# Moving three quarters of the modulations into the prompt's attention, latent pages on 32 partitions by 4 keys, the prompt's final norm between the last expert rows

## What was changed

- `modulation_rows` keeps the first of the four sets: 6 strips, three to a round, two rounds. The other 18 strips are made inside the prompt's attention in nine rounds of two strips. Each strip has one weight buffer; the load for a round is issued when the products of the round before are done. The products of round r stand in TensorE's program of pass r // 2 + 1 behind query tile 3 of the first or the second head, the sums in VectorE's. For this the attention's loop over passes is written out in every engine's program.
- A latent page (128 keys of 256 + 32 numbers) came as 128 rows on 128 partitions; now a page lies on 32 partitions with four consecutive keys in each, and the four pages of a group lie under one another.
- The final norm is no stage any more: the prompt's four tiles are normed at set slots of the last expert tiles, and the samples' tile behind the last slot.

```diff
         with nc.sbuf_tensor("cT", [P, DC, DB + 1], F32) as cT:
             setup(nc, a, sbuf, sem, bank, x, ident, cT, stat)
             modulation_rows(nc, a, sbuf, sem, bank, cT, mod_rows)
-
-        kept = ExitStack()
-        latent = mla(nc, a, o, sbuf, sem, bank, x, ident, mod, mod_rows, stat, rstd, junk, tiles, kept)
+            latent = mla(nc, a, o, sbuf, sem, bank, x, ident, mod, mod_rows, stat, rstd, junk, tiles, kept, cT)
...
-        renew_semaphores()
-        final_norm(nc, a, o, sbuf, sem, x, stat, rstd, junk, tiles)
...
-    STRIPS = 4
-    ROUNDS = 4 * 6 // STRIPS
+    STRIPS = 3
+    ROUNDS = 6 // STRIPS
...
             load(1)
-            for r in range(2, ROUNDS):
-                sp.wait_ge(S_ps, r - 1)
-                load(r)
...
                 if u == U // 2 + 1 and not last:
                     prep[name](eng, 2 * i + 2, 0)
+                prep["beside"](name, i, u)
             body(i, amid)
         prep[name](eng, 0, 0)
-        with eng.Fori(0, rounds - 1) as i:
-            run(i, False)
-        run(rounds - 1, True)
+        for i in range(rounds):
+            run(i, i == rounds - 1)
...
+    STRIPS, COLS = 2, 512
+    per = 3 * D // COLS
+    ROUNDS = 3 * per // STRIPS
+    N = DB + 1
+    mw = [sbuf(s, f"md_w{j}", [P, DC, COLS]) for j in range(STRIPS)]
...
+    PE_AT = {(r // 2 + 1, 3 + 4 * (r % 2)): r for r in range(ROUNDS)}
+    DVE_AT = {(r // 2 + 1 + r % 2, 5 - 4 * (r % 2)): r for r in range(ROUNDS)}
+
+    def modulation_products(r):
+        pe = nc.tensor
+        for j in range(STRIPS):
+            pe.wait_ge(md_in[j], 16 * (r + 1))
+        pe.wait_ge(S_mrow, STRIPS * r)
+        for c in range(DC):
+            for j in range(STRIPS):
+                last = pe.matmul(bank[1][strip(j), :], cT[:, c, :], mw[j][:, c, :], start=(c == 0), stop=(c == DC - 1))
+        last.then_inc(S_mps, 1)
+
+    def modulation_sums(r):
+        dve = nc.vector
+        dve.wait_ge(S_mps, r + 1)
+        dve.wait_ge(S_mvec[r % 2], vectors(r))
+        if r >= 2:
+            dve.wait_ge(S_mst[r % 2], 16 * STRIPS * (r // 2))
+        for j in range(STRIPS):
+            nc.vector.tensor_tensor(rows[strip(j), r % 2, :], bank[1][strip(j), :], bias[strip(j), r % 2, :], ALU.add).then_inc(S_mrow, 1)
...
+            load(0)
+            load_vectors(0)
+            load_vectors(1)
+            for r in range(ROUNDS):
+                if r + 1 < ROUNDS:
+                    sp.wait_ge(S_mps, r + 1)
+                    load(r + 1)
+                sp.wait_ge(S_mrow, STRIPS * (r + 1))
...
+                for j in range(STRIPS):
+                    ls, n = divmod(STRIPS * r + j, per)
+                    sp.dma_start(mod_rows[:, 1 + ls, n * COLS:(n + 1) * COLS], rows[strip(j), r % 2, :]).then_inc(S_mst[r % 2], 16)
+                if r + 2 < ROUNDS:
+                    load_vectors(r + 2)
...
+FINAL_AT = {0: AT[7] + 172, 1: AT[7] + 182, 2: AT[8] + 64, 3: AT[9] + 20, NTP: ALL + MIX_AT}
...
-                    sp.dma_start(kv[slot][:, j, 0:KL], a["cache_mla_ckv"][0, bass.ds(page, 1)].rearrange("a p l -> p (a l)")).then_inc(kv_in[slot], 16)
-                    sp.dma_start(kv[slot][:, j, KL:KL + ROPE], a["cache_mla_kpe"][0, bass.ds(page, 1)].rearrange("a p l -> p (a l)")).then_inc(kv_in[slot], 16)
+                    strip = kv_rows[slot][j * P // GP:(j + 1) * P // GP, :]
+                    sp.dma_start(strip[:, 0:GP * KL], a["cache_mla_ckv"][0, bass.ds(page, 1)].rearrange("a (r k) l -> r (a k l)", k=GP)).then_inc(kv_in[slot], 16)
+                    sp.dma_start(strip[:, GP * KL:GP * (KL + ROPE)], a["cache_mla_kpe"][0, bass.ds(page, 1)].rearrange("a (r k) l -> r (a k l)", k=GP)).then_inc(kv_in[slot], 16)
...
+            sp.wait_ge(S_ktop, 4 * 2 * PH)
+            sp.dma_start(final_gain, a["final_g"].unsqueeze(0).to_broadcast([P, D])).then_inc(S_fg, 16)
...
+            def final(t):
+                n = list(FINAL_AT).index(t)
+                inverse(1, 8 + n)
+                if n == 0:
+                    dve.wait_ge(S_fg, 16)
+                nc.vector.scalar_tensor_tensor(out=y[t], in0=x[:, t, :], scalar=sq[:, 2:3], in1=final_gain, op0=ALU.mult, op1=ALU.mult).then_inc(S_y, 1)
...
+            def final_squares(t):
+                n = list(FINAL_AT).index(t)
+                act.wait_ge(S_out, 3 * (TILES.index((1, t)) + 1))
+                act.wait_ge(S_rm, 7 + n)
+                act.wait_ge(S_ktop, 4 * 2 * PH)
+                squares(t, 0)
+                root(1, 12 + n)
```

More of the change, by code:

```diff
@@ L149, in build @@
         mod_rows = nc.dram_tensor("mod_rows", (DB + 1, 4, 3 * D), F32).ap()
+        kept = ExitStack()
         with nc.sbuf_tensor("cT", [P, DC, DB + 1], F32) as cT:
@@ L341, in norm_steps, with mla @@
     ch.step(nc.vector.tensor_tensor(h[:], h[:], mod[kind][:, 0:D], ALU.add))
-def mla(nc, a, o, sbuf, sem, bank, x, ident, mod, mod_rows, stat, rstd, junk, tiles, kept):
+def mla(nc, a, o, sbuf, sem, bank, x, ident, mod, mod_rows, stat, rstd, junk, tiles, kept, cT):
     ckvS = sbuf(kept, "ckvS", [P, KL], side="right")
@@ L363, in mla @@
             mla_project(nc, a, o, sbuf, sem, bank, x, ident, mod, stat, rstd, junk, tiles, q, ckv, ckvT, kpe, kT, wuk, wuv)
-        mla_prompt(nc, a, sbuf, sem, bank, ident, q, ckvT, kT, wuk, wuv, o_tok)
+        mla_prompt(nc, a, sbuf, sem, bank, ident, q, ckvT, kT, wuk, wuv, o_tok, cT, mod_rows)
         mla_sample_queries(nc, sbuf, sem, bank, ident, q, kpe, ckv, ckvT, wuk, qlT, qpT, kpeT, ckvS, ckvTS)
@@ L628, in dve_body @@
         nc.vector.memset(inv[:], 0.0).then_inc(S_ofree, 1)
-        with dve.Fori(0, rounds) as i:
+        for i in range(rounds):
             ch.round(i * PER)
@@ L658, in dve_body @@
                     outputs(u - 1)
+                prep["beside"]("dve", i, u)
             outputs(U - 1)
@@ L662, in attend, with mla_prompt @@
     return pool_body, pe_body, act_body, dve_body
-def mla_prompt(nc, a, sbuf, sem, bank, ident, q, ckvT, kT, wuk, wuv, o_tok):
+def mla_prompt(nc, a, sbuf, sem, bank, ident, q, ckvT, kT, wuk, wuv, o_tok, cT, mod_rows):
     s = ExitStack()
@@ L697, in ready @@
         wait_apart(pe, S_qk, 2 * h + 2, (S_in, 16))
+    STRIPS, COLS = 2, 512
[3 more added lines that the diff above has]
+    mw = [sbuf(s, f"md_w{j}", [P, DC, COLS]) for j in range(STRIPS)]
+    bias, gain, rows = [sbuf(s, "md_" + n, [P, 2, COLS]) for n in ("bias", "gain", "rows")]
+    strip = lambda j: slice(64 + 32 * j, 64 + 32 * j + N)
+    md_in = [sem(f"md_w_in{j}") for j in range(STRIPS)]
+    S_mps, S_mrow, S_mgain = [sem("md_" + n) for n in "row_ps row gained".split()]
@@ new lines, in mla_prompt @@
+    S_mvec, S_mst = [[sem(f"md_{n}{k}") for k in range(2)] for n in ("vec_in", "stored")]
+    scaled = lambda r: r % 3 == 1
+    gained = lambda r: STRIPS * sum(1 for k in range(r) if scaled(k))
+    vectors = lambda r: 16 * sum(STRIPS * (2 if scaled(k) else 1) for k in range(r % 2, r + 1, 2))
+    PE_AT = {(r // 2 + 1, 3 + 4 * (r % 2)): r for r in range(ROUNDS)}
[9 more added lines that the diff above has]
+        last.then_inc(S_mps, 1)
@@ new lines, in modulation_sums @@
+    def modulation_sums(r):
[6 more added lines that the diff above has]
+            nc.vector.tensor_tensor(rows[strip(j), r % 2, :], bank[1][strip(j), :], bias[strip(j), r % 2, :], ALU.add).then_inc(S_mrow, 1)
+        if scaled(r):
+            dve.wait_ge(S_mrow, STRIPS * (r + 1))
+            for j in range(STRIPS):
+                nc.vector.scalar_tensor_tensor(out=rows[strip(j), r % 2, :], in0=rows[strip(j), r % 2, :], scalar=1.0,
+                                               in1=gain[strip(j), r % 2, :], op0=ALU.add, op1=ALU.mult).then_inc(S_mgain, 1)
@@ L699, in mla_prompt, with beside @@
+    def beside(name, i, u):
+        if name == "pe" and (i, u) in PE_AT:
+            modulation_products(PE_AT[i, u])
+        if name == "dve" and (i, u) in DVE_AT:
+            modulation_sums(DVE_AT[i, u])
     units = [dict(head=g, t=n, q=qT[g][:, n * P:(n + 1) * P], k=kTs[g][:, 0:(n + 1) * P], n=(n + 1) * P,
@@ L702, in mla_prompt @@
         nc, sbuf, sem, bank, s, "at_", H // 2, units, MLA_SCALE,
-        dict(pool=pool_prep, pe=pe_prep, act=act_prep, ready=ready, sets=2, ident=ident[:], settled=(S_in, 16)),
+        dict(pool=pool_prep, pe=pe_prep, act=act_prep, ready=ready, sets=2, ident=ident[:], settled=(S_in, 16), beside=beside),
         v_of=lambda i, u, kt: v[:, kt, bass.ds((2 * i + units[u]["head"]) * HD, HD)],
@@ L709, in _, with load, load_vectors @@
             sp.dma_start(causal[:], a["k_causal"]).then_inc(S_in, 16)
+            def load(r):
+                for j in range(STRIPS):
+                    ls, n = divmod(STRIPS * r + j, per)
+                    ls, at = 1 + ls, (1 + ls) % 2 * 3 * D + n * COLS
+                    src = a["w_mod"][ls // 2][:, at:at + COLS]
+                    sp.dma_start(mw[j][:], src.rearrange("(c p) n -> p c n", p=P)).then_inc(md_in[j], 16)
+            def load_vectors(r):
```

(44 more changed lines are left out.)

## What the kernel has to compute

```python
for i in range(DEPTH):
    sh1p, sc1p, g1p, sh2p, sc2p, g2p = modulation(c_prompt, w_mod[i], b_mod[i])   # silu(c) @ w + b, split in 6
    sh1s, sc1s, g1s, sh2s, sc2s, g2s = modulation(c_sample, w_mod[i], b_mod[i])
    hp, hs = modulate(x_p, ln1_g[i], sh1p, sc1p), modulate(x_s, ln1_g[i], sh1s, sc1s)
    # even layers: mla_prompt / mla_sample over cache_ckv[page_table], cache_kpe[page_table]; odd: sliding window
    x_p, x_s = x_p + g1p * op, x_s + g1s * os_
    x_p = x_p + g2p * peer(modulate(x_p, ln2_g[i], sh2p, sc2p), ...)
    x_s = x_s + g2s * peer(modulate(x_s, ln2_g[i], sh2s, sc2s), ...)
y_prompt, y_sample = rmsnorm(x_p, final_g), rmsnorm(x_s, final_g)
```

## The kernel as it stood

| | before |
|---|---|
| median of three runs | 4434.69 us (4431.17 to 4437.53) |
| profiled execution: time, span | 4426.35 us, 4424.6 us |
| PE busy | 3677.5 us (83%) |
| VectorE busy | 2496.6 us (56%) |
| GpSimd busy | 2399.8 us (54%) |
| ScalarE busy | 1035.7 us (23%) |
| DMA | 1424.46 MB, mean 322 GB/s |
| mean granted TensorE clock | 0.91 |

### Its profile

The page is one execution under the profiler, slowest core; times in us unless marked ns, Lnnn a source line. Parts: engine busy times, 40 slices in busy tenths (PEclk is TensorE's granted clock), DMA queues, the critical chain, the costliest instruction groups (busy, mean ns, idle before and its releaser), DMA issues. The chain is left out here.

```text
span 4424.6 us, 40708 instructions
## 1 busy us (share of the span) xinstructions
PE 3677.5 (83%) x11481; PEld 1828.7 (41%) x11481; DVE 2496.6 (56%) x6053; ACT 1035.7 (23%) x2641; POOL 2399.8 (54%) x2380
## 2 busy tenths in 40 slices
PE   2378779599999999989998989978777788877876
PEld 0144445245444454544464444634332234443321
DVE  1123526756566646754568556667767445594553
ACT  0012211134333334332311232112111112111111
POOL 0010000277777777775555656556577656557774
PEclk8688989799999999999998999999888888988888
DMA  9600012499999999999899989999999999989997
GB/s 339 249 0 7 0 63 59 147 396 380 386 379 382 371 390 387 387 376 398 328 390 345 401 338 343 366 370 402 335 386 402 386 365 368 402 326 409 409 409 301
DMA packets 519767, 1424.46 MB, mean 322 GB/s; under 512 B 89010, under 2 KB 157171, under 8 KB 518900
## 3 DMA queue, kind: packets, MB, share of 16 engines
q0 software_dynamic: 331776, 1208.11, 70.7%
q1 hardware_dynamic: 187364, 213.60, 14.3%
q10 hardware_dynamic: 432, 0.44, 0.0%
HBM read 1416.51 MB, written 7.14 MB: 322 GB/s over the span
## 5 line engine op out<-in xcount | busy, mean ns | idle before, releaser
L2007 PE MATMUL bank<-px_rows,px_d 128*128 128x512 f32 (+1 forms) x2304 | 1294.0, 645 | 348.3 <-DMA px_rows<-in_peer_v,px_experts 272.8
L1377 POOL DMA_INDIRECT px_rows<-in_peer_v,px_experts x1152 | 1173.4, 1019 | 731.8 <-PE bank L2008 467.5
L1377 POOL DMA_INDIRECT px_rows<-in_peer_u,px_experts x1152 | 1190.3, 1033 | 619.1 <-issue 309.6
L1404 DVE SCALAR_TENSOR_TENSOR px_rows<-px_rows,bank 128x1024 f32<-128x1024 f32 x768 | 920.9, 1218 | 732.4 <-DMA px_rows<-in_peer_u,px_experts 705.1
L2008 PE MATMUL bank<-px_rows,px_d 128*128 128x512 f32 (+1 forms) x2304 | 1247.1, 624 | 0.0
L2007 PEld LDWEIGHTS bank<-px_rows,px_d 128*128 128x128 f32 (+1 forms) x2304 | 410.7, 197 | 793.4 <-issue 655.4
L2008 PEld LDWEIGHTS bank<-px_rows,px_d 128*128 128x128 f32 (+1 forms) x2304 | 451.5, 196 | 626.5 <-issue 626.5
L1404 DVE SCALAR_TENSOR_TENSOR px_rows<-px_rows,h 128x1024 f32<-128x1024 f32 x384 | 457.6, 1220 | 98.9 <-DMA px_rows<-in_peer_u,px_experts 97.6
L1741 ACT ACTIVATE px_d<-ident,px_coef 128x128 f32<-128x128 f32 x1024 | 353.0, 394 | 558.1 <-DVE px_coef L1415 537.5
L1504 DVE TENSOR_REDUCE px_ntop<-bank 128x1 f32<-128x512 f32 (+1 forms) x72 | 46.0, 638 | 273.5 <-PE bank L2030 273.1
L2196 PE MATMUL bank<-px_room 128*128 128x256 f32 (+1 forms) x1024 | 178.9, 328 | 0.0
(11 more groups left out here) (349 smaller groups left out, 3823.1 us busy)
## 6 DMA issues: line engine op xcount, KB each, us to landing
mr_w<-in_w_mod SPq DMA_DIRECT2D x24, 2048.0 KB, 20.0
px_room<-in_cache_mla_ckv SPq DMA_DIRECT2D x256, 128.0 KB, 5.3
px_room<-in_peer_w_q SPq DMA_DIRECT2D x64, 512.0 KB, 8.5
px_rows<-in_peer_u,px_experts POOLq DMA_INDIRECT x1152, 8.5
px_rows<-in_peer_v,px_experts POOLq DMA_INDIRECT x1152, 9.0
px_room<-in_swa_w_qkv SPq DMA_DIRECT2D x36, 512.0 KB, 9.3
px_room<-in_swa_w_o SPq DMA_DIRECT2D x24, 512.0 KB, 8.2
pk_w<-in_peer_w_q SPq DMA_DIRECT2D x16, 512.0 KB, 3.9
```

The source lines that it names most:

```text
L1377: pool.indirect_dma_start(row_buf[n % RING][:], None, table, offset(ap=experts[:, at:at + 1], axis=0)).then_inc(landed[n % RING], 16)
L1404: nc.vector.scalar_tensor_tensor(out=u[:], in0=u[:], scalar=1.0, in1=h, op0=ALU.mult, op1=ALU.mult, accum_out=dots[:, slot % KEEP:slot % K ...
L2007: pe.matmul(bank[0][0:m, :], d[:, 0:m], v[:, 0:512], start=first, stop=last)
```

## A guess before measuring

Weight loading bounds the opening and would bound the attention; the PE is nearly full in the page stretch. Opening -107, attention +65, tail -12, pages and unrolling -15 sum to -69 us: 4366 us, range 4320 to 4400.

## Measured

Run time went up by 1.2%.

The changed kernel takes 4483.33 us, the median of four runs (4480.43 to 4495.74), against 4432.93 us before: the ratio is 1.0121, 95% interval 1.0109 to 1.0133. It is slower by 50 us where 69 less were forecast.

What follows compares the result with a forecast made beforehand.

Steps and rivals of the forecast that it cites:

- fewer and longer page transfers: Latent pages: with the PE busy 195.15 of 200 us, fewer, longer transfers take at most 10 us off.
- a load of about 14 us: Attention: two strips load in 12.5 us, about 14 with latency, starting only when the round before is multiplied.
- 4.7 us: Attention: 16 matmuls on two strips take about 4.7 us, since 64 on four strips took 9.47.
- 65 us back: Attention: nine rounds of loads and products, bound by the load, give 65 us of the opening's gain back.
- the forecast 19: Attention: the nine modulation rounds stand some 19 us apart instead of 11.4 us a head.
- Forecast 107 and 12 us: Opening: six strips left to load remove about 107 us; tail: one tile left to norm removes 12 us.
- The forecast's way to slower: Attention: 20.0 us per strip pair gives back 111 us; programs and norms cost 25 more: 4451 us; slower had chance 0.04.
- The 5 us that writing out the attention's loop was to save: Attention: unrolling its loop over passes saves perhaps 5 us.

## Afterwards

### Why the prediction was wrong

**The main cause: the page layout slows the gathers.** The forecast said that fewer and longer page transfers take at most 10 us off, because the PE was busy 195 of 200 us there; a loss from them it did not consider. Measured, the new pages alone made the old kernel 78 us slower (4511.13 against 4433.53 us), and with the old pages put back the changed kernel took 4408.14 us instead of 4483.33. The step that failed is the inference from "the PE is the limit" to "the DMA can only gain": the DMA's share was full as well (1.01), at 381 GB/s, so the gathers had no slack to lose. With the pages on 32 neighbouring partitions a gather packet took 162 ns on average instead of 150, the bandwidth fell to 358 GB/s, and the stretch of the pages grew from 1088.9 to 1168.3 us. VectorE's and the PE's waits for gathered rows rose from 46 and 12 us to 96 and 43 within 900 us of it. This term is 89 of the 138 us between the forecast's -69 us and the +69 us of the profiled executions. The other large part is the attention's, below: even with the old pages put back, 4408.14 us lies above the forecast's range of 4320 to 4400 us.

**It is the place, not the packet.** The same packets of 4 KB and 512 bytes on every fourth partition took 4402.74 us, without the loss. Pages on 64 neighbours with packets half as long took 4482.83 us, with all of it. The Trainium skill, SBUF - State Buffer, section Door 1: The DMA port swizzle, says that DMA bandwidth depends on how many of the memory's 16 ports a transfer's partitions reach, and that partitions 0 to 31 and 0 to 63 reach the same eight of them; by its table, every fourth partition reaches all 16. The measurements agree with that rule in all four layouts: the two that reach eight ports by it were slow (4483.33 and 4482.83 us), the two that reach 16 were not (4408.14 and 4402.74 us). The rule speaks of the transfer's own bandwidth; that another queue's packets slow down too is what these runs add. No trace of this case shows which port or DMA engine a packet used, so where the packets met stays open.

**The part that held.** That the forecast put the gain from fewer packets at 10 us at most was right: with a third of the page queue's packets and no loss (pages on every fourth partition, share 9.6% against 11.7% with the old pages put back) the kernel took only 5 us less than with the old pages, a difference within both intervals. That fits the PE as the limit of this stretch (195.56 of 200 us busy).

**The attention: the mechanism was right, a size was off.** It was forecast that nine rounds of products stand in the PE's order, each behind a load of about 14 us that starts only when the products before it, 4.7 us, are done, and that this gives 65 us back. It gave 95. The load was sized well: products began 13.4 to 14.8 us after the load's issue. The failed term is the products. They took 7.04 us at the full clock (granted 1.00) and 8.5 to 10.0 us in the eight later rounds, so a round came every 23 us ((492.26 - 305.47) / 8) instead of the forecast 19, while a head without a round had taken 11.9 us (177.8 / 15) and not 11.4.

The 4.7 us were half of the 9.47 us that four strips had taken (64 records in the trace against 32 for two strips). The rows show two errors in that. A strip's sum over 1024 inputs is eight products, each of which leaves two records, so a round has 16 steps whatever the number of strips. These are steps of a round of four strips in the kernel before, early and late, and the granted clock in the two stretches (stretch, PE busy, clock, DMA share, GB/s):

```profile
90.44 0.17 PEld L267 LDWEIGHTS bank<-mr_w,cT 128*9 128x9 f32 x4 [0.68 <-issue]
91.30 0.17 PEld L267 LDWEIGHTS bank<-mr_w,cT 128*9 128x9 f32 x4 [0.68 <-issue]
...
96.86 0.11 PEld L267 LDWEIGHTS bank<-mr_w,cT 128*9 128x9 f32 x4 [0.32 <-issue]
97.29 0.11 PEld L267 LDWEIGHTS bank<-mr_w,cT 128*9 128x9 f32 x4 [0.32 <-issue]
...
89.60:95.50 5.90, 5.86 (x28) 0.50 1.05 388
95.60:99.60 4.00, 4.00 (x40) 1.00 1.05 387
```

and these of a round of two strips in the changed kernel, at a granted clock of 1.00:

```profile
306.33 0.10 PEld L717 LDWEIGHTS bank<-md_w,cT 128*9 128x9 f32 x2 [0.33 <-issue]
306.76 0.10 PEld L717 LDWEIGHTS bank<-md_w,cT 128*9 128x9 f32 x2 [0.33 <-issue]
```

At the full clock a step took 0.43 us with four strips beside each other and with two, so half the strips saved nothing: 16 such steps are about 7 us either way. And the 9.47 us were no price at one clock: the steps of that round came every 0.85 us at first and every 0.43 us from 44.4 us on. The later rounds of the changed kernel were longer than 7.04 us in the same way: each stood behind 1.7 to 4.5 us without work for the PE and ran its first 4.5 us at a granted clock of 0.50 to 0.67.

With the loads after the first left out (and the old pages) the kernel took 38 us less than with the old pages alone; with seven eighths of the products left out, and all loads, 67 us less. Then the rounds stood 15.5 us apart, the load and what was left of the products: the two follow one another, as forecast.

**The opening and the tail.** Forecast 107 and 12 us, measured 105.5 and 12.0. Both were read off single events with no other stage running beside them.

**The sum.** -105.5 in the opening, +95 in the attention, +79 in the page stretch, -12 in the tail, and 13 us elsewhere make the 69 us by which the profiled executions differ. The forecast's way to slower (20.0 us for each pair of strips) did not come: a strip landed in 10.8 us at the median and 14.3 at most. The 5 us that writing out the attention's loop was to save cannot be told apart in these runs. What the 11.6 us between the latents and the last addition are was not tried. In one execution each, the kernel before needed 2465.3 us there and 2470.2 with the new pages alone, both without the norms between the last rows; with them the changed kernel needed 2476.9, 2472.0 with the old pages put back and 2478.4 with the pages on every fourth partition.

### What to carry to other kernels

A transfer is not cheap because it has few packets: ask where it lands, and what else writes there at that time. Spread a load that runs beside saturated transfers over all partitions (a stride works as well as a range, where the order of the rows is free), and when two resources are both full, treat a change to either as one that can lose. Work moved into another stage's engine order costs its full length there plus the wait for its data, and a wait can cost the clock of what follows. Before scaling a price read from a row, ask what it goes by and which clock it ran at: here the time went by the steps of a sum and not by the strips beside each other, so rounds of four strips would have needed the products half as often (not tried).

### What the runs showed of the hardware

- Pages of 128 KB on 32 or 64 neighbouring partitions lengthened the packets of another queue's gathers from 150 to 162 ns on average, though the pages are only 9% of the bytes in that stretch (32.32 of 32.32 + 326.54 MB).
- A step of products of nine rows by 512 columns in float32 (one record in each strip) took 0.43 us at a granted clock of 1.00 with two strips beside each other, with three (the changed kernel's opening, 54.96 to 59.25 us) and with four, and 0.85 us with four at 0.50. Sixteen steps in two strips took 7.04 us.
- The granted clock was at its lower level (0.50, 1.2 GHz) while the PE waited 4.4 us for a load, 0.56 in the 4.6 us after and 1.00 in the next 4.5. Over the attention's rounds it was 0.84 in the changed kernel, 0.86 with the old pages put back and 0.97 with the loads left out as well. A wait of 2.96 us in the run with the old pages was followed by products at 1.00.
